# Spreading eight norms' roots over the partitions: a trip through DRAM in place of float32 identity products

## The chip, the cores and the metric

The kernel runs on the 8 cores of one Trainium2 chip, one program on all of them. Each core takes one prompt sequence (2048 positions) and 16 of the 128 sample sequences (8 positions each, so 128 columns). The metric is the device time in microseconds (us) of the slowest core; lower is better.

## The reference, cut to what matters

Two trunk layers, each with a mixer and a convolutional feed-forward block (ConvFFN). Ahead of each of the four stands an RMSNorm over the 1024 features of a position, scaled and shifted by a conditioning vector; a last RMSNorm makes the output.

```python
def rmsnorm(x, g):
    xf = x.astype(jnp.float32)
    y = xf * lax.rsqrt(jnp.mean(xf * xf, axis=-1, keepdims=True) + EPS)
    return (y * g.astype(jnp.float32)).astype(x.dtype)
...
        h = rmsnorm(x, norm_mix[l]) * (1 + sc1) + sh1
        ...
        x = x + g1 * mix
        h = rmsnorm(x, norm_ffn[l]) * (1 + sc2) + sh2
        up, nffn = causal_dwconv(h @ ffn_up[l], ffn_prev[l], ffn_conv_w[l], ffn_conv_b[l])
        ga, va = jnp.split(up, 2, axis=-1)
        x = x + g2 * ((jax.nn.gelu(ga) * va) @ ffn_down[l])
    y = rmsnorm(x, norm_final)
```

The root is one number for each position. Everything here stands with features on the 128 partitions and positions along the row, so each root has to be there in all 128 partitions.

## The kernel before, in words

The residual is held in SBUF in float32 as two streams: A is positions 0 to 1023 (`xa`) and the 128 sample columns (`xs_t`), B is positions 1024 to 2047 (`xb`). The program is eight stages, one block for one stream each: m0A, m0B (mixer of layer 0), f0A, f0B (its ConvFFN), m1A, m1B, f1A, f1B. A ConvFFN stage is one with 22 rounds j of up-projection (PE), convolution taps (VectorE, `Y<-E`), gelu (ScalarE) and product (`R<-Y`), with the down-projection units of it and of the stage before put between them; what PE makes for a unit, VectorE adds to the residual from PSUM.

While a stage runs, the norm that the next block of the *other* stream needs is fed in between. Its steps are a list (`STEPS_A`, `STEPS_B`, `STEPS_F`), and `feed_table` deals the list over the stage's feed calls; every engine makes the same calls at the same places of its own program and does what is its own of each step. `None` is a step in which nothing is done, so it is distance. The steps of a norm:

- `sq`, `sqs`: ScalarE squares the residual, in bf16.
- `sums`: PE adds them over the features, so that `pN` has a column of 128 positions for each of 8 (or, with the samples, 9) columns c; VectorE adds epsilon into `rs` (128 x 9), and GpSimd raises `rs` to the power -0.5 (`rs<-rs,nh`). Partition t, column c is the root of position 128 c + t.
- `bcast`: PE multiplies each column of `rs`, broadcast over 128 columns, with a float32 identity (`spread`), which gives the root of every position in all partitions, in one of the three PSUM pairs `pp` (of 1024 columns, taken in turn by all work of PE), and for the samples in `pN`.
- `rcopy`: ScalarE copies them into `rstd` (128 x 1152) and sets the PSUM pair free.
- `aps0`, `aps1`: VectorE applies root, scale and shift to the samples, in three instructions of 1024 columns. `ap`: for each half and each of 8 feature blocks VectorE multiplies 512 columns of the residual by scale and root (`bg<-xa,mod,rstd`), and ScalarE adds the shift into `ha` or `hb`, the next block's input. `fin`, `fins`: the last norm's output, straight into `ha<-xa,par_t,rstd`, which SP stores.

The opening (first norm of stream A) and the ending (last norm of stream B) do the same with code of their own, and `rstd` is used in the opening too.

SP's queue issues loads and stores of activations in the order of its program and waits in it; GpSimd's queue issues the weights' loads, each when its slot of seven is free. PE's weights `w_ada` (the conditioning) are loaded a piece at a time in m0A to m1A.

Of the kernel before, what the change touches and what calls it, by code (L numbers as in the profile page):

```python
# [36 lines left out]
STEPS_A = SQ_STEPS + ["sqs", None, None, "sums", None, None, None, None, "bcast", "rcopy", None, "aps0", "aps1"] + AP_STEPS  # L37
STEPS_B = SQ_STEPS + [None, None, "sums", None, None, None, None, "bcast", "rcopy", None] + AP_STEPS
STEPS_F = SQ_STEPS + ["sqs", None, None, "sums", None, None, None, None, "bcast", "rcopy", None] + \
# [97 lines left out]
def make_plan():  # L137
# [7 lines left out]
    def feed(s, f):  # L145
        steps, pieces = f.next()
        for x in steps:
            if x == "sums":
                pl.small(("sums", s))
            elif x == "bcast":  # L150
                pl.pair(("bcast", s))
                if s in ("m0B", "f0B", "m1B", "f1B"):
                    pl.small(("bcast", s))
        for l, p in pieces:
            ada(l, p)
            pl.tick()
# [197 lines left out]
def build_program():  # L354
# [19 lines left out]
    bs1_d = din("bs1", [1, D])  # L374
    wada_d = din("w_ada", [2, 24, 128, 2048])
# [70 lines left out]

    ops_out = [sem(f"ops_out{g}") for g in range(4)]
# [53 lines left out]

    def rst(ti):
        return rstd_t[:, ti * 512:ti * 512 + (512 if ti < 2 else 128)]
# [44 lines left out]
    NORMS = ("m0A", "m0B", "f0A", "f0B", "m1A", "m1B", "f1A", "f1B")  # L548
    NST = {"m0A": 1, "m0B": 0, "f0A": 1, "f0B": 0, "m1A": 1, "m1B": 0, "f1A": 1, "f1B": 0}
# [110 lines left out]
    def pe_program(e):  # L660
# [58 lines left out]
        def feed(s, f):  # L719
            steps, pieces = f.next()  # L720
            st = NST[s]
            for x in steps:
                if x == "sums":
                    small(("sums", s))
                    e.wait_ge(sq_made, SQ0[s] + 8)
                    last = sums(st, 0)
                    e.wait_ge(sq_made, SQ0[s] + (17 if st == 0 else 16))
                    last = sums(st, 1)
                    if st == 0:
                        last = sums(st, 2)  # L730
                    last.then_inc(pn_full, 1)
                elif x == "bcast":
# [320 lines left out]
    def act_program(e):  # L1053
# [277 lines left out]
        def opening():  # L1331
# [8 lines left out]
            act(rst(0), PP[n % 3][:, 0:512], AF.Copy).then_inc(rst_made, 1)  # L1340
# [3 lines left out]
            act(rst(1), PP[n % 3][:, 512:1024], AF.Copy).then_inc(pp_free[n % 3], 1)  # L1344
# [33 lines left out]
    def dve_program(e):  # L1378
# [8 lines left out]
        def root_in(key, c0, n):  # L1387
# [42 lines left out]
        def feed(s, f):  # L1430
# [3 lines left out]
            for x in steps:  # L1434
                if x == "sums":
                    root_in(("sums", s), 0, 9 if st == 0 else 8)
                elif x == "aps0":
                    e.wait_ge(*freed(("bcast", s)))
                    e.wait_ge(pn_free, pl.pn[("bcast", s)] + 1)
# [4 lines left out]
                elif x == "fins":  # L1444
                    e.wait_ge(ha_made, HA0[s])
                    e.wait_ge(pn_free, pl.pn[("bcast", s)] + 1)
# [5 lines left out]
                elif x[0] == "ap":  # L1452
# [3 lines left out]
                    if st == 1 and ti == 0 and k0 == 0:  # L1456
                        e.wait_ge(*freed(("bcast", s)))
                    if st == 0 and ti == 0 and k0 == 0:
                        e.wait_ge(hs_made, HS0[s] + 1)
                    for k in (k0, k0 + 1):  # L1460
                        n = ti * 8 + k
                        e.wait_ge(ha_made, HA0[s] + max(n - 3, 0))
                        stt(bg_t[:, k % 4, :], xseg(st, k, ti * 512, 512), modp(sc + k), rst(ti), ALU.mult,
                            ALU.mult).then_inc(bw_made, 1)
                elif x[0] == "fin":
                    _, ti, k0 = x
                    if ti == 0 and k0 == 0:
# [279 lines left out]
        def opening():  # L1747
            def scale_x(ti, ks):
                for k in ks:
                    tt(xb_t[:, ti, k, :], xa_t[:, ti, k, :], rst(ti), ALU.mult).then_inc(xr_made, 1)  # L1750

            ada(0, 0)
            root_in(("sums", "open0"), 0, 4)
# [3 lines left out]
            root_in(("sums", "open1"), 4, 5)  # L1757
# [412 lines left out]
    def sp_program(e):  # L2170
# [43 lines left out]
        def mixer0(s, st):  # L2214
            if st == 0:
# [43 lines left out]
        def mixer1(s, st):  # L2259
            if st == 0:  # L2260
# [7 lines left out]
                store(osg_d[:, :], E[2][:, 0:1024], osg_out)  # L2268

# [140 lines left out]
```

## Time and profile before

| what | value |
|---|---|
| time, median of 3 runs | 1536.23 us (1535.91 to 1536.95) |
| the profiled execution, its own time | 1536.94 us |
| its span, slowest core (core 5) | 1535.4 us |
| spans of the 8 cores | 1524.4 to 1535.4 us |
| granted TensorE clock, mean of the core | 0.979 |
| PE, VectorE, ScalarE, GpSimd busy | 93%, 68%, 52%, 22% |
| share of the chain that ended last | PE 74%, ScalarE 7%, VectorE 7%, DMA 6%, issue 5% |

The span is the time from a core's first to its last instruction; what is timed lies about 1.5 us around it. A busy share is an average over stages that differ. The chain is followed back from the last instruction through what released each. PE is matmul, PEld its weight loads; L664 is the one line by which all matmuls are written, L1382 and L1385 are VectorE's two helpers, so the tile's names tell instructions apart.

### The profile page before, as it was taken

To read this page: it belongs to the slowest core of one execution; us is meant where nothing else is said; L and a number is where in the kernel's file an instruction comes from. 1 tells how busy PE (TensorE), PEld (TensorE's weight loads), DVE (VectorE), ACT (ScalarE), POOL (GpSimd) and SP (SyncE) were. 2 spreads that over 40 slices of the span, in tenths; PEclk is the share of its full clock that TensorE was granted. 3 is DMA by queue.
4 is the path that set the end of the run, shared out by engine and by line. 5 is a ranking of instruction groups with operands and counts; after the bars stand their busy time and mean duration, and the time that the engine had idled before them with its cause. 6 is when DMAs were issued, how large, how long until landed. Compare 5 with 4: busy or idle time off the path is not lost.

```text
span 1535.4 us, 27105 instructions; the slowest of 8 cores (1524.4 to 1535.4 us)
## 1 busy us (share of the span) xinstructions
PE 1434.3 (93%) x9294; PEld 748.5 (49%) x9294; DVE 1036.7 (68%) x1061; ACT 799.8 (52%) x978; POOL 338.3 (22%) x773
## 2 busy tenths in 40 slices
PE   1777998999999999999998999999999999999996
PEld 1434553445555544454456566544454544444444
DVE  1755557667679777759755533666767877767886
ACT  3344145557466555746545515546737663665453
POOL 2202112122223312223213002112222231222120
PEclk9978999999999999999999999999999999999998
DMA  9929647655549644456634733445444534445623
GB/s 215 213 75 156 115 70 117 119 102 92 104 88 150 106 79 85 86 90 107 108 67 71 137 51 56 80 81 97 78 74 78 94 65 82 78 72 121 135 49 111
DMA packets 62251, 151.71 MB, mean 99 GB/s; under 512 B 12962, under 2 KB 27938, under 8 KB 61604
## 3 DMA queue, kind: packets, MB, share of 16 engines
q0 software_dynamic: 33984, 120.34, 47.4%
q1 hardware_dynamic: 28132, 29.64, 6.3%
q8 instruction: 76, 1.25, 0.3%
q14 instruction: 59, 0.48, 0.1%
HBM read 252.42 MB, written 17.85 MB: 176 GB/s over the span
## 4 chain that ended last, share of the span: by engine, by line
PE 74%; ACT 7%; DVE 7%; DMA 6%; issue 5%; POOL 1%; DVEq 0%; ACTq 0%; SPq 0%; POOLq 0%
PE pp L664 68%; PE pS L664 4%; DMA wsl<-w_ada 4%; ACT Y L1055 4%; DVE Y L1382 3%; ACT E L1055 2%; PE pN L664 2%; ACT hb L1055 1%; DVE R L1385 1%; DVE Y L1385 1%; DMA xa<-xp 1%; DMA R<-stp 1%; ACT ha L1055 1%; DMA yp<-ha 0%; DVE ha L1382 0%
## 5 line engine op out<-in xcount | busy, mean ns | idle before, releaser
L1382 DVE SCALAR_TENSOR_TENSOR Y<-E,par_t,Y 128x1184 f32<-128x1184 f32 (+1 forms) x368 | 502.2, 1367 | 236.5 <-ACT Y L1055 181.1
L664 PE MATMUL pp<-ha,wsl 128*128 128x512 bf16 (+1 forms) x1840 | 430.4, 385 | 2.4 <-DVE xa L1382 1.0
L664 PE MATMUL pp<-R,wsl 128*128 128x512 bf16 (+2 forms) x1928 | 421.6, 375 | 0.7 <-DVE xb L1382 0.7
L664 PE MATMUL pp<-hb,wsl 128*128 128x512 bf16 x1792 | 403.2, 384 | 7.2 <-DVE xb L1382 5.9
L1055 ACT ACTIVATE E<-pp 128x1024 f32<-128x1024 f32 x192 | 196.2, 1023 | 310.3 <-PE pp L664 301.2
L664 PEld LDWEIGHTS pp<-R,wsl 128*128 128x128 bf16 x1928 | 185.2, 98 | 211.4 <-issue 1.1
L1055 ACT ACTIVATE Y<-E,par_t 128x1184 f32<-128x1184 f32 (+1 forms) x184 | 240.6, 1308 | 86.1 <-DVE E L1385 28.4
L664 PEld LDWEIGHTS pp<-hb,wsl 128*128 128x128 bf16 x1792 | 175.5, 99 | 219.9 <-issue 19.2
L664 PEld LDWEIGHTS pp<-ha,wsl 128*128 128x128 bf16 x1840 | 177.2, 100 | 196.8 <-issue 18.9
L1857 POOL COPY cffn<-E 128x2 f32<-128x2 f32 x176 | 86.2, 490 | 436.8 <-ACT E L1055 436.8
L1385 DVE TENSOR_TENSOR R<-Y 128x1184 bf16<-128x1184 f32 (+1 forms) x86 | 112.2, 1305 | 6.1 <-ACT Y L1055 5.3
L1055 ACT ACTIVATE Y<-Y 128x1184 f32<-128x1184 f32 (+1 forms) x88 | 97.9, 1112 | 17.4 <-DVE Y L1382 17.3
L1382 DVE SCALAR_TENSOR_TENSOR xa<-pp,mod,xa 128x1024 f32<-128x1024 f32 x64 | 79.8, 1279 | 31.6 <-PE pp L664 31.6
L1382 DVE SCALAR_TENSOR_TENSOR xb<-pp,mod,xb 128x1024 f32<-128x1024 f32 (+3 forms) x80 | 83.4, 1066 | 23.7 <-PE pp L664 23.7
L1055 ACT ACTIVATE Y<-pp 128x1024 f32<-128x1024 f32 x33 | 33.5, 1014 | 102.4 <-PE pp L664 72.9
L1853 POOL DMA_DIRECT2D wsl<-ffn_up x88 | 46.9, 533 | 179.3 <-PE pp L664 84.0
L664 PE MATMUL pS<-ha,wsl 128*128 128x128 bf16 x896 | 70.1, 223 | 9.0 <-ACT E L1055 6.1
L664 PEld LDWEIGHTS pS<-ha,wsl 128*128 128x128 bf16 x896 | 58.3, 99 | 35.2 <-issue 19.1
L664 PE MATMUL pN<-sc_t,wsl 128*128 128x17 bf16 x768 | 26.8, 172 | 46.9 <-DMA wsl<-w_ada 39.5
L1055 ACT ACTIVATE E<-pS 128x128 f32<-128x128 f32 x92 | 24.4, 265 | 79.2 <-PE pS L664 73.2
L1055 ACT ACTIVATE hb<-xb 128x512 bf16<-128x512 f32 (+2 forms) x88 | 46.6, 580 | 25.5 <-DVE xb L1382 25.5
L664 PEld LDWEIGHTS pN<-sc_t,wsl 128*128 128x128 bf16 x768 | 25.6, 97 | 59.7 <-issue 53.5
(114 smaller groups left out, 1002.2 us busy)
## 6 DMA issues: line engine op xcount, KB each, us to landing
wsl<-ffn_up POOLq DMA_DIRECT2D x88, 512.0 KB, 5.6
wsl<-w_ada POOLq DMA_DIRECT2D x48, 512.0 KB, 9.8
wsl<-ffn_down POOLq DMA_DIRECT2D x32, 448.0 KB, 5.5
wsl<-w_in POOLq DMA_DIRECT2D x16, 512.0 KB, 11.8
wsl<-w_out POOLq DMA_DIRECT2D x16, 512.0 KB, 6.9
wsl<-ffn_down POOLq DMA_DIRECT2D x16, 512.0 KB, 5.6
wsl<-w_uv POOLq DMA_DIRECT2D x16, 512.0 KB, 6.3
o_ffn_s<-E SPq DMA_DIRECT2D x88, 80.0 KB, 4.1
```

Of the source, the lines that this page charges most:

```text
L664: last = e.matmul(out, lhsT=l, rhs=r, start=start and i == 0, stop=stop and i == len(terms) - 1)
L1055: return e.activation(out=out, in_=in_, func=func, **kw)
L1382: return e.scalar_tensor_tensor(out=out, in0=in0, scalar=scalar, in1=in1, op0=op0, op1=op1)
L1385: return e.tensor_tensor(out=out, in0=in0, in1=in1, op=op)
L1853: e.dma_start(out=wsl[slot][:, 0:n], in_=src).then_inc(w_full[slot], 16)
L1857: return e.tensor_copy(out=out, in_=in_)
```

## The change

Eight fed-in norms spread their roots in another way. After GpSimd has made `rs`, SP stores it to a DRAM tensor `root` (128 rows of 9 float32), waits for the store, and loads it back into `rstd`: all 1152 numbers, 4608 bytes in one run, into each of the 128 partitions. The steps `bcast` and `rcopy` are gone; `rput` stands two steps behind `sums` and `rget` three behind `rput`, where `bcast` stood, with as many steps in the list as before. In the mixer stages, where SP makes no feed calls, store and load are put between its other stores.

As DRAM keeps a row of `rs` together, position 128 c + t comes to lie at t * 9 + c of `rstd`. The readers get a view: for each column c the 128 positions with a step of nine float32. The opening still uses products and copies, and its three copies write in that order. The load of `rstd` waits until the norm before has used it. In SP's program `hist_load(1, 0)` moves from ahead of f0B to behind it.

```diff
-STEPS_A = SQ_STEPS + ["sqs", None, None, "sums", None, None, None, None, "bcast", "rcopy", None, "aps0", "aps1"] + AP_STEPS
+STEPS_A = SQ_STEPS + ["sqs", None, None, "sums", None, "rput", None, None, "rget", None, None, "aps0", "aps1"] + AP_STEPS
...
+    root_d = nc.dram_tensor("root", [8, 128, 9], F32, kind="Internal").ap()
...
+    rst_v = rstd_t[:, :].rearrange("p (t c) -> p c t", c=9)
+
     def rst(ti):
-        return rstd_t[:, ti * 512:ti * 512 + (512 if ti < 2 else 128)]
+
+        return rst_v[:, 8, :] if ti == 2 else rst_v[:, ti * 4:ti * 4 + 4, :]
+
+    def blocks(ap):
+        return ap.rearrange("p (c t) -> p c t", t=128)
...
-                elif x == "bcast":
-                    pp, full = pair(("bcast", s))
-                    e.wait_ge(rs_made, RS0[s] + 1)
-                    for c in range(8):
-                        last = spread(pp[:, c * 128:c * 128 + 128], c)
-                    last.then_inc(full, 1)
-                    if st == 0:
-                        small(("bcast", s))
-                        spread(pN[:, 384:512], 8).then_inc(pn_full, 1)
...
-                elif x == "rcopy":
-                    n = pl.pr[("bcast", s)]
-                    e.wait_ge(pp_full[n % 3], n // 3 + 1)
-                    act(rstd_t[:, 0:1024], PP[n % 3][:, :], AF.Copy).then_inc(pp_free[n % 3], 1)
-                    if st == 0:
-                        e.wait_ge(pn_full, pl.pn[("bcast", s)] + 1)
-                        act(rstd_t[:, 1024:1152], pN[:, 384:512], AF.Copy).then_inc(pn_free, 1)
...
                     if st == 1 and ti == 0 and k0 == 0:
-                        e.wait_ge(*freed(("bcast", s)))
+                        e.wait_ge(root_in[NI[s]], 16)
...
-                        stt(bg_t[:, k % 4, :], xseg(st, k, ti * 512, 512), modp(sc + k), rst(ti), ALU.mult,
+                        stt(blocks(bg_t[:, k % 4, :]), blocks(xseg(st, k, ti * 512, 512)), modp(sc + k), rst(ti), ALU.mult,
                             ALU.mult).then_inc(bw_made, 1)
...
-                    tt(xb_t[:, ti, k, :], xa_t[:, ti, k, :], rst(ti), ALU.mult).then_inc(xr_made, 1)
+                    tt(blocks(xb_t[:, ti, k, :]), blocks(xa_t[:, ti, k, :]), rst(ti), ALU.mult).then_inc(xr_made, 1)
...
+        def root_put(s):
+            e.wait_ge(rs_made, RS0[s] + 1)
+            store(root_d[NI[s]], rs_t[:, :], root_out[NI[s]])
+
+        def root_get(s):
+            i = NI[s]
+            e.wait_ge(root_out[i], 16)
+            if i == 0:
+                e.wait_ge(xr_made, 16)
+                e.wait_ge(hs_made, 1)
+            else:
+                e.wait_ge(bw_made, BW0[s])
+            load(rstd_t[:, :], root_d[i].rearrange("p c -> (p c)").unsqueeze(0).to_broadcast([128, 1152]), root_in[i])
```

PE's instructions in stage m0A, before and then after: the norm of m0A is fed in here, `pN<-ones_bf,hb` are its sums, `pN<-Y` and `pp<-Y` belong to the pooling map.

```order
33 L664 MATMUL pp<-ha,wsl 128x512 x16
34 L664 MATMUL pN<-ones_bf,hb 128x1 x64
35 L664 MATMUL pS<-ha,wsl 128x128 x8
...
38 L664 MATMUL pp<-ident,rs 128x128 x8
39 L664 MATMUL pN<-Y,wsl 128x128
40 L664 MATMUL pp<-Y,wsl 128x512 x2
```

```order
32 L671 MATMUL pp<-ha,wsl 128x512 x16
33 L671 MATMUL pN<-ones_bf,hb 128x1 x64
34 L671 MATMUL pS<-ha,wsl 128x128 x8
...
37 L671 MATMUL pp<-ha,wsl 128x512 x16
38 L671 MATMUL pN<-Y,wsl 128x128
39 L671 MATMUL pp<-Y,wsl 128x512 x2
```

The eight float32 products are gone, and the PSUM pair that they took goes to the pooling map; the rest stands in its old order.

SP's queue in the same stage and m0B, before and then after (`o_pool_s`, `o_sconv_s`: outputs of the samples' carried rows; `hist`: the ConvFFN's rows).

```order
8 L2177 DMA o_pool_s<-R 128x368 x4
9 L2177 DMA o_sconv_s<-E 128x160 x4
10 L2174 DMA hist<-stf 128x64
11 L2177 DMA o_pool_p<-cpool 128x60
```

```order
8 L2170 DMA o_pool_s<-R 128x368 x4
9 L2170 DMA o_sconv_s<-E 128x160
10 L2170 DMA root<-rs 128x9
11 L2167 DMA rstd<-root 128x1152
12 L2170 DMA o_sconv_s<-E 128x160 x3
13 L2167 DMA hist<-stf 128x64
14 L2170 DMA root<-rs 128x9
15 L2167 DMA rstd<-root 128x1152
16 L2170 DMA o_pool_p<-cpool 128x60
```

Store and load of m0A's roots stand behind the first of four stores of `o_sconv_s`, those of m0B's ahead of its first store.

## Rows read from the trace of the kernel before

**Rows 1.** The page: busy time, share and instructions of PE.

```profile
PE 1434.3 (93%) x9294; PEld 748.5 (49%) x9294; DVE 1036.7 (68%) x1061; ACT 799.8 (52%) x978; POOL 338.3 (22%) x773
```

**Rows 2.** The page: chain that ended last, shares of the span by engine.

```profile
PE 74%; ACT 7%; DVE 7%; DMA 6%; issue 5%; POOL 1%; DVEq 0%; ACTq 0%; SPq 0%; POOLq 0%
```

**Rows 3.** Tile of the identity: durations in ns (least, median, most), first and last start.

```profile
L664 PE MATMUL pp<-ident,rs x152: 272/275/560, 28.3 to 1528.2; 128*128 128x128 f32 x152
L664 PE MATMUL pN<-ident,rs x10: 275/275/421, 39.9 to 1387.4; 128*128 128x128 f32 x10
```

**Rows 4.** Timeline of stage m1B (start, us, engine), from root to first use.

```profile
951.22 1.84 POOL L1861 TENSOR_TENSOR rs<-rs,nh 128x9 f32<-128x9 f32 x1
958.98 1.95 PE L664 MATMUL pp<-ident,rs 128*128 128x128 f32 x16
...
963.89 1.02 ACT L1055 ACTIVATE rstd<-pp 128x1024 f32<-128x1024 f32 x1
965.25 1.23 DVE L1385 TENSOR_TENSOR bg<-xs_t,rstd 128x1024 f32<-128x1024 f32 x1
```

**Rows 5.** Timeline, the same in stages m0A and m0B: root made, first use.

```profile
104.00 1.67 POOL L1861 TENSOR_TENSOR rs<-rs,nh 128x8 f32<-128x8 f32 x1 [5.99 <-DVE rs L1389]
118.79 1.41 DVE L1382 SCALAR_TENSOR_TENSOR bg<-xb,mod,rstd 128x512 f32<-128x512 f32 x2 [2.31 <-ACT rstd L1055]
220.87 1.83 POOL L1861 TENSOR_TENSOR rs<-rs,nh 128x9 f32<-128x9 f32 x1 [12.05 <-DVE rs L1389]
232.82 1.22 DVE L1385 TENSOR_TENSOR bg<-xs_t,rstd 128x1024 f32<-128x1024 f32 x1
```

**Rows 6.** DMA issues: count, KB each, median us to landing.

```profile
R<-gv SPq DMA_DIRECT2D x1, 512.0 KB, 7.0
o_ffn_p<-cffn SPq DMA_DIRECT2D x2, 44.0 KB, 1.7
o_sconv_p<-csc SPq DMA_DIRECT2D x1, 4.0 KB, 8.1
```

**Rows 7.** Groups of VectorE by form: busy us, mean ns of one.

```profile
L1382 DVE SCALAR_TENSOR_TENSOR xa<-pp,mod,xa 128x1024 f32<-128x1024 f32 x64 | 79.8, 1279 | 31.6 <-PE pp L664 31.6
L1382 DVE SCALAR_TENSOR_TENSOR bg<-xb,mod,rstd 128x512 f32<-128x512 f32 x64 | 44.6, 746 | 2.5 <-ACT rstd L1055 2.3
L1385 DVE TENSOR_TENSOR R<-R 128x352 f32<-128x352 f32 x4 | 2.2, 544 | 4.8 <-POOL R L1857 4.1 <-DVE Y L1385 0.7
```

**Rows 8.** Windows where `rstd` is read: length; busy PE, PEld, DVE, ACT, POOL; clock, DMA, GB/s.

```profile
31.10:54.80 23.70, 14.77 (x168) 9.10 (x169) 16.71 (x36) 10.91 (x18) 4.39 (x7) 1.00 1.04 171
118.80:143.40 24.60, 15.38 (x174) 8.46 (x175) 17.43 (x29) 12.30 (x18) 3.95 (x9) 0.86 1.04 160
232.80:259.40 26.60, 21.13 (x126) 9.46 (x127) 19.83 (x29) 13.45 (x19) 5.13 (x10) 0.87 0.96 153
463.70:497.30 33.60, 33.25 (x284) 18.07 (x283) 32.41 (x46) 21.66 (x29) 11.08 (x23) 1.00 1.00 160
709.80:744.20 34.40, 31.18 (x187) 14.61 (x186) 33.54 (x43) 20.67 (x26) 11.13 (x17) 1.00 0.70 121
857.10:876.70 19.60, 19.60 (x174) 11.53 (x173) 16.03 (x27) 13.54 (x22) 2.11 (x4) 1.00 0.75 127
965.20:983.20 18.00, 18.00 (x109) 9.14 (x108) 17.74 (x23) 12.57 (x18) 1.05 (x2) 1.00 0.37 63
1185.60:1217.60 32.00, 30.99 (x188) 15.71 (x187) 30.88 (x36) 21.91 (x29) 7.42 (x16) 1.00 0.44 77
1395.00:1405.20 10.20, 8.94 (x43) 3.89 (x41) 10.20 (x14) 2.27 (x2) 3.70 (x5) 1.00 0.76 200
1429.40:1441.90 12.50, 9.45 (x42) 3.98 (x41) 12.44 (x15) 3.51 (x4) 2.30 (x6) 0.94 0.78 197
```

**Rows 9.** Timeline of PE: in m0A, and the first matmul of f1A.

```profile
122.43 0.55 PE L664 MATMUL pN<-sc_t,wsl 128*128 128x17 bf16 x16 [3.76 <-DMA wsl<-w_ada]
986.67 0.61 PE L664 MATMUL pS<-ha,wsl 128*128 128x128 bf16 x8
```

More of the change, by code:

```diff
@@ L36 @@
 AP_STEPS = [("ap", ti, k) for ti in range(2) for k in range(0, 10, 2)]
-STEPS_A = SQ_STEPS + ["sqs", None, None, "sums", None, None, None, None, "bcast", "rcopy", None, "aps0", "aps1"] + AP_STEPS
-STEPS_B = SQ_STEPS + [None, None, "sums", None, None, None, None, "bcast", "rcopy", None] + AP_STEPS
-STEPS_F = SQ_STEPS + ["sqs", None, None, "sums", None, None, None, None, "bcast", "rcopy", None] + \
+STEPS_A = SQ_STEPS + ["sqs", None, None, "sums", None, "rput", None, None, "rget", None, None, "aps0", "aps1"] + AP_STEPS
+STEPS_B = SQ_STEPS + [None, None, "sums", None, "rput", None, None, "rget", None, None] + AP_STEPS
+STEPS_F = SQ_STEPS + ["sqs", None, None, "sums", None, "rput", None, None, "rget", None, None] + \
     [("fin", ti, k) for ti in range(2) for k in range(0, 8, 2)] + ["fins"]
@@ L149, in feed @@
                 pl.small(("sums", s))
-            elif x == "bcast":
-                pl.pair(("bcast", s))
-                if s in ("m0B", "f0B", "m1B", "f1B"):
-                    pl.small(("bcast", s))
         for l, p in pieces:
@@ L445, in build_program @@
     wm_in, wb_in = sem("wm_in"), sem("wb_in")
+    root_out = [sem(f"root_out{i}") for i in range(8)]
+    root_in = [sem(f"root_in{i}") for i in range(8)]
     ops_out = [sem(f"ops_out{g}") for g in range(4)]
@@ L548, in build_program @@
     NORMS = ("m0A", "m0B", "f0A", "f0B", "m1A", "m1B", "f1A", "f1B")
+    NI = {s: i for i, s in enumerate(NORMS)}
     NST = {"m0A": 1, "m0B": 0, "f0A": 1, "f0B": 0, "m1A": 1, "m1B": 0, "f1A": 1, "f1B": 0}
@@ L1339, in opening @@
             e.wait_ge(ob_full, 1)
-            act(rst(0), PP[n % 3][:, 0:512], AF.Copy).then_inc(rst_made, 1)
+            act(rst(0), blocks(PP[n % 3][:, 0:512]), AF.Copy).then_inc(rst_made, 1)
             e.wait_ge(x_in[1], 16)
@@ L1385, in tt, with mean_in @@
             return e.tensor_tensor(out=out, in0=in0, in1=in1, op=op)
-        def root_in(key, c0, n):
+        def mean_in(key, c0, n):
             e.wait_ge(pn_full, pl.pn[key] + 1)
@@ L1435, in feed @@
                 if x == "sums":
-                    root_in(("sums", s), 0, 9 if st == 0 else 8)
+                    if NI[s] > 0:
+                        e.wait_ge(root_out[NI[s] - 1], 16)
+                    mean_in(("sums", s), 0, 9 if st == 0 else 8)
                 elif x == "aps0":
-                    e.wait_ge(*freed(("bcast", s)))
-                    e.wait_ge(pn_free, pl.pn[("bcast", s)] + 1)
+                    e.wait_ge(root_in[NI[s]], 16)
                     e.wait_ge(ha_made, HA0[s])
@@ L1456, in feed @@
                     if st == 1 and ti == 0 and k0 == 0:
-                        e.wait_ge(*freed(("bcast", s)))
+                        e.wait_ge(root_in[NI[s]], 16)
                     if st == 0 and ti == 0 and k0 == 0:
@@ L1467, in feed @@
                     if ti == 0 and k0 == 0:
-                        e.wait_ge(*freed(("bcast", s)))
+                        e.wait_ge(root_in[NI[s]], 16)
                     for k in (k0, k0 + 1):
                         i = fin_out()
-                        stt(stg_a[:, i * 512:(i + 1) * 512], xseg(0, k, ti * 512, 512), par(P_NFIN + k), rst(ti), ALU.mult,
-                            ALU.mult).then_inc(fin_made, 1)
+                        stt(blocks(stg_a[:, i * 512:(i + 1) * 512]), blocks(xseg(0, k, ti * 512, 512)), par(P_NFIN + k), rst(ti),
+                            ALU.mult, ALU.mult).then_inc(fin_made, 1)
             for l, p in pieces:
@@ L1756, in opening @@
             scale_x(0, range(8))
-            root_in(("sums", "open1"), 4, 5)
+            mean_in(("sums", "open1"), 4, 5)
             ada(0, 2)
@@ L1782, in seg_root @@
                 c0, n = SEGS[si]
-                root_in(("sums", f"end{si}"), c0 // 128, n // 128)
+                if si == 0:
+                    e.wait_ge(root_out[7], 16)
+                mean_in(("sums", f"end{si}"), c0 // 128, n // 128)
             def seg_rows(si):
@@ L2183, in fin_store @@
             store(yp_d[:, k, st * 1024 + c0: st * 1024 + c0 + n], stg_a[:, i * 512:i * 512 + n], fs_out[i])
+        def root_put(s):
[10 more added lines that the diff above has]
+            load(rstd_t[:, :], root_d[i].rearrange("p c -> (p c)").unsqueeze(0).to_broadcast([128, 1152]), root_in[i])
         def feed(s, f):
             for x in f.next()[0]:
-                if x == "fins":
+                if x == "rput":
+                    root_put(s)
+                elif x == "rget":
+                    root_get(s)
+                elif x == "fins":
                     i = FINS[fins[0]][0]
@@ L2223, in mixer0 @@
                     store(oss_d[:, i, :], E[(i + 1) % 2][:, 1026:1186], oss_out[i % 2])
-            else:
+                    if i == 0:
+                        root_put(s)
+                        root_get(s)
+            else:
+                root_put(s)
+                root_get(s)
                 e.wait_ge(cp_made, 8)
@@ L2268, in mixer1 @@
                 store(osg_d[:, :], E[2][:, 0:1024], osg_out)
+            root_put(s)
+            root_get(s)
         def ending():
@@ L2284, in sp_program @@
         ffn("f0A", 0)
+        ffn("f0B", 1)
         hist_load(1, 0)
-        ffn("f0B", 1)
         mixer1("m1A", 0)
+        mixer1("m1B", 1)
         ffn("f1A", 0)
```

6 lines of the change are left out of this document (2 added, 4 removed).

## The prediction

> **What bounds the kernel now.** I read the page's first part and its chain first. PE is busy for 1434.3 us of 1535.4 [rows 1], and 74% of the chain that ended last runs through PE [rows 2]: what is taken off PE is nearly all time saved, and what makes PE wait is nearly all time lost. An average tells nothing of a stage, so I read next the ten stretches in which `rstd` is used [rows 8]. Each row gives the length and then the busy time of PE, PEld, DVE. The reader is to see two kinds. In the opening and the mixer stages m0A and m0B VectorE is idle for 7.0, 7.2 and 6.8 us of its stretch. In the ConvFFN stages and m1B it is not: 32.41 of 33.60, 33.54 of 34.40, 17.74 of 18.00, 30.88 of 32.00, and in the two stretches of f1B 10.20 of 10.20 and 12.44 of 12.50. There PE and VectorE are both full, and one more microsecond of VectorE has nowhere to go. That is where this change has to be judged, since it takes work from PE and alters how VectorE reads.
>
> **What is taken off PE.** Tile `ident` gives 275 ns for one float32 product by its record [rows 3], but they are pipelined: the eight products of one norm (16 records) take 1.95 us together [rows 4]. Eight norms give 8 x 1.95 = 15.6 us. Four of them also have the samples' product, two records of 275 ns that overlap [rows 3]; I put 0.2 us for each, 0.8 in all. Sum 16.4 us. In m0A it brings nothing: after the products PE waits there 3.76 us for a `w_ada` load [rows 9], at a DMA share of 1.04 in the stretch [rows 8], and it would only wait sooner. That leaves 16.4 - 1.95 = 14.4 us. The other seven have no such wait of PE behind them that would take more than a part, so I count them whole.
>
> **What is taken off ScalarE and PSUM.** Eight copies of 1.02 us [rows 4] and four of the samples' columns. ScalarE's busy time is far under the length in every stretch [rows 8], so I count nothing. One PSUM pair less is asked for, in turn, per norm: this helps PE run ahead, and I keep it inside the cover that I assume below.
>
> **What the DMAs cost.** The root must come later by a store of 4.5 KB and a load of 576 KB, in series. No row shows either. The nearest for the store are 44 KB in 1.7 us and 4 KB in 8.1 us; for the load 512 KB in 7.0 us [rows 6], so some 7.9 us for 576 KB, and no DMA in sight takes under 1.7 us. In series that is 3.4 to 16.0 us. I take 10, the middle: the load's bytes are sure, and of the store's two rows neither is nearer, more bytes in less time. The room is from the end of the power to the first use: in m0A 118.79 - 105.67 = 13.1 us and in m0B 232.82 - 222.70 = 10.1 us [rows 5], in m1B 965.25 - 953.06 = 12.2 us [rows 4], and in the other five it is longer. With 10 us the root is in time everywhere, and the term is 0. If it were late, VectorE would stand at the first multiply with the residual's adds from PSUM behind it in its program, and PE would wait for the pairs that those set free. SP's queue is held while it waits for `rs` and for its own store; behind it in m0A stand the stores of `o_sconv_s`, in f0A and f1A one `o_ffn_s` and the next `hist` load. In the list `rput` has two steps and `rget` three more to stand on, so I expect both waits to be over when SP comes to them: 0. The moved `hist` load feeds f1A only: 0.
>
> By the Trainium skill, DMA: Bandwidth & Descriptors, Anatomy of one DMA, a DMA has about 2 us fixed and its bytes at 436 GB/s; as an estimate from that page, store and load would be 2.0 + 3.4 = 5.4 us, inside the bounds and also in time.
>
> **What the new order of `rstd` costs.** Every reader now takes each root 36 bytes behind the last. From 512 to 1024 columns the instruction grows from 746 to 1279 ns, so 1.04 ns an element [rows 7]. Nothing in the trace reads single elements at such a step. The nearest row is `R<-R` of 352 columns, 16 runs of 22 with a gap behind each: 544 ns, no more than the slope allows [rows 7]. So the lower end is 0. But there 22 neighbours stand behind each jump and here none does, and that row can't speak for a jump at each element. The upper end that I take is a second step per element, 512 x 1.04 = 0.53 us. Between them I take 0.40 us, three quarters, since the row of runs tells that jumps as such are cheap when neighbours follow, and here that excuse is gone. It meets 16 instructions in each of eight norms and 16 in the opening, and five of the samples' with twice the columns, 0.8 us: 57.6 + 4.0 = 61.6 us more of VectorE. By stage 6.4 us (m0A, f0A, m1A, f1A) or 7.2 (opening, m0B, f0B, m1B, f1B).
>
> The Trainium skill speaks against this change here: Vector Engine (DVE) Microarchitecture Reference, 5.2 Measured stream behaviour on trn2, has a port at full rate only for runs of two or more adjacent words, and 1.73 in place of 1.05 ns a column when one source jumps at each element. As an estimate from that page it is 0.35 us for 512 columns, and the term below would be some 26 us in place of 30. No run here shows it yet.
>
> **How much of that PE feels.** From each stretch of rows 8 the idle time of VectorE is what can take it up; where the idle time is a wait for others (opening, m0A, m0B) I count half of it. The overrun: opening 7.2 - 3.5 = 3.7; m0A 6.4 - 3.6 = 2.8; m0B 7.2 - 3.4 = 3.8; f0A 6.4 - 1.2 = 5.2; f0B 7.2 - 0.9 = 6.3; m1A 6.4 - 3.6 = 2.8; m1B 7.2 - 0.3 = 6.9; f1A 6.4 - 1.1 = 5.3; f1B 7.2 - 0.1 = 7.1. PE is ahead of VectorE by at most the three PSUM pairs. Where PE isn't waiting yet (f0A, m1A, f1A: busy nearly the whole length) I let that hide 2.5 us, and 1 us in m0A, m0B, f0B and f1B, where its busy time already falls short. In m1B the last multiply ends at 983.2, and the next block's first matmul stands at 986.67 [rows 9], with a shift by ScalarE between: 2 us of cover, since f1A can't start before its input is whole. In the opening nothing covers. So 3.7 + 1.8 + 2.8 + 2.7 + 5.3 + 0.3 + 4.9 + 2.8 + 6.1 = 30.4 us.
>
> **Sum.** The profiled execution took 1536.9 us: 1536.9 - 14.4 + 30.4 = 1552.9. It lies 0.7 above the median of the runs, so 1552 is the forecast: slower by 1.0%.
>
> **Rivals.** *The step costs nothing* (18%). Then only the gain is left: 1536.2 - 14.4 = 1522. For it speaks the row of runs; against it that it has neighbours. This is the case on the other side, and it decides at the point where the overruns come under 14.4 us, which by the working above is a price near 0.25 us an instruction.
>
> *The step costs half as much, or PE's lead covers more* (20%). At 0.20 us a stage has 3.2 or 3.6 us more. f0A, m1A, f1A and m0A are covered; opening, m0B, f0B, m1B and f1B keep 0.1 to 2.5 us each, some 8 in all: 1536.2 - 14.4 + 8 = 1530. Against it: VectorE is at 96 to 100% in five of ten stretches.
>
> *The step costs more than a second pass* (7%), 0.75 us an instruction. The stretches have no more idle time to give, so all of the additional 0.35 us comes through: 144 x 0.35 + 5 x 0.7 = 54 us, 1606. The same section of the Trainium skill has 2.5 ns a column for two sources that step 24 words, which as an estimate is 0.74 us; here one source steps 9.
>
> *The root comes late as well* (10%). At 16 us from store and load it is 2.9 us late in m0A, 5.9 in m0B, 3.8 in m1B, 12.6 in all on top of the forecast: 1565. The DMA share of 0.96 to 1.04 in m0A and m0B speaks for it [rows 8]; against it, the load can be issued before that stretch's weights are.
>
> **The numbers.** The forecast has 45%, with a range of its own of 1542 to 1562. A measurement of this kernel can tell about 0.2%, 3 us, from no change. Faster: 18% and 12 of the 20 of the second rival, 30%. Same: 7% of that rival. Slower: 63%. The range has to reach down into the first rival's 1522 and up over the late root; 1521 to 1580 leaves out a part of the first and all of the third.
>
> **What the profile after would show.** `bg<-xb,mod,rstd` near 1150 ns, where 746 stands now; if it stays, the main term is 0. PE's time before `pp` matmuls with VectorE as the releaser grows in f0B, m1B to f1A and f1B. No `ident` in the eight stages and PE's busy time less by 16. A landing of `rstd<-root` under 8 us, and no wait of VectorE for it. The prediction is wrong if the readers are as fast as before, if PE's lead covers far more than 2.5 us, or if the first multiply of a stage waits for the load.

## The result and the profile after

| | before | after |
|---|---|---|
| time, median, 4 runs of each | 1536.59 us | 1591.86 us |
| the profiled execution | 1536.94 us | 1593.17 us |
| span, slowest core (5 in both) | 1535.4 us | 1591.6 us |
| spans of the 8 cores | 1524.4 to 1535.4 us | 1579.6 to 1591.6 us |
| granted TensorE clock, mean | 0.979 | 0.965 |

The ratio of the times is 1.037 (95% interval 1.030 to 1.044). The change makes the kernel slower by 3.7%, and the time lies above the range of the prediction, 1521 to 1580. In some executions, of any of these kernels, the cores of one die show a lower granted clock and the time is some per cent longer: the ratios here and below leave these out, the medians do not.

The page of after, busy time of each engine and the chain that ended last; they answer to [rows 1, 2].

```profile
PE 1434.3 (90%) x9158; PEld 736.7 (46%) x9158; DVE 1095.1 (69%) x1061; ACT 794.2 (50%) x966; POOL 342.8 (22%) x773
...
PE 63%; DVE 13%; ACT 8%; DMA 8%; issue 7%; POOL 1%; DVEq 0%; ACTq 0%; SPq 0%; POOLq 0%
```

136 matmul records are gone, VectorE has 58 us more work in the same number of instructions, and its share of the chain went from 7 to 13%, that of DMA from 6 to 8%. PE's busy time did not fall: there are fewer instructions, but the granted clock is lower.

Tile `rstd` of after by form: durations in ns (least, median, most), first and last start; the first row answers to [rows 7].

```profile
L1373 DVE SCALAR_TENSOR_TENSOR bg<-xb,mod,rstd x64: 1115/1140/1165, 120.7 to 1267.6; 128x512 f32<-128x512 f32 x64
...
L1376 DVE TENSOR_TENSOR xb<-xa,rstd x16: 1045/1074/1087, 30.6 to 56.3; 128x512 f32<-128x512 f32 x16
...
L1376 DVE TENSOR_TENSOR bg<-xs_t,rstd x5: 1989/1996/2018, 59.3 to 1496.8; 128x1024 f32<-128x1024 f32 x5
```

Every reader of `rstd` is slower: 746 ns has become 1140, so 0.39 us for 512 columns. The other two forms stood at 687 and 1218 ns in before. The copies of ScalarE that write `rstd` in the opening went from 597 to 1078 ns.

Now the way of the roots. The timeline of after in stage m0A, from the power to the first use, answers to [rows 5]:

```profile
108.31 1.67 POOL L1854 TENSOR_TENSOR rs<-rs,nh 128x8 f32<-128x8 f32 x1 [5.99 <-DVE rs L1380]
110.05 0.33 SPq L2170 DMA_DIRECT2D root<-rs  x1
112.99 0.33 SPq L2167 DMA_DIRECT2D rstd<-root  x1
120.70 1.12 DVE L1373 SCALAR_TENSOR_TENSOR bg<-xb,mod,rstd 128x512 f32<-128x512 f32 x1
```

The load is issued 2.9 us after the store, and VectorE's first multiply has no wait in brackets: in time. So it is in six of the eight stages. The same rows in m1A:

```profile
854.12 1.65 POOL L1854 TENSOR_TENSOR rs<-rs,nh 128x8 f32<-128x8 f32 x1
856.79 0.37 SPq L2170 DMA_DIRECT2D o_sgv<-E  x1
857.26 1.35 SPq L2170 DMA_DIRECT2D root<-rs  x1
873.04 0.32 SPq L2167 DMA_DIRECT2D rstd<-root  x1
884.28 1.12 DVE L1373 SCALAR_TENSOR_TENSOR bg<-xb,mod,rstd 128x512 f32<-128x512 f32 x1 [14.56 <-DMA rstd<-root]
```

And in m1B, which answers to [rows 4]:

```profile
981.25 1.84 POOL L1854 TENSOR_TENSOR rs<-rs,nh 128x9 f32<-128x9 f32 x1
983.16 0.32 SPq L2170 DMA_DIRECT2D root<-rs  x1
994.30 0.32 SPq L2167 DMA_DIRECT2D rstd<-root  x1
1005.09 2.00 DVE L1376 TENSOR_TENSOR bg<-xs_t,rstd 128x1024 f32<-128x1024 f32 x1 [13.05 <-DMA rstd<-root]
```

Here SP can issue the load only 15.8 and 11.1 us after it issued the store, since the store of 4.5 KB takes that long. The load then needs 11 us, and VectorE stands for 14.6 and 13.1 us. The DMA issues of after between 855 and 885 us (count, KB each, us to landing) show what it shares the engines with:

```profile
wsl<-w_uv POOLq DMA_DIRECT2D x5, 512.0 KB, 15.9
rstd<-root SPq DMA_DIRECT2D x1, 576.0 KB, 11.1
...
o_sgv<-E SPq DMA_DIRECT2D x1, 512.0 KB, 12.9
root<-rs SPq DMA_DIRECT2D x1, 4.5 KB, 15.7
```

PE's waits in after (us in total, times, longest):

```profile
PE pp L671 <- DVE R L1376: 16.0, 4, 11.7
PE pp L671 <- DVE xb L1373: 15.9, 6, 6.5
PE pS L671 <- DVE R L1376: 14.6, 3, 13.3
```

In before the one for `xb` was 6.5 us, and PE has no wait for VectorE with `R` among its larger ones. The longest of the two with `R`, 11.7 us in m1B and 13.3 in m1A, are the two late loads handed on to PE. The growth of the one for `xb` is the slower VectorE: in e1 below, where only the step is gone, it is back at 7.0. Last, the stretches of after that follow the two waits (length; busy PE, PEld, DVE, ACT, POOL; clock, DMA, GB/s), as [rows 8] has them for before:

```profile
884.20:905.70 21.50, 17.79 (x124) 9.71 (x124) 21.27 (x25) 13.42 (x21) 1.58 (x3) 0.82 0.32 51
1005.00:1030.10 25.10, 15.59 (x78) 6.95 (x78) 24.80 (x23) 12.90 (x18) 2.66 (x6) 0.81 0.19 32
```

VectorE now fills both. In before the granted clock was 1.00 in both; now it averages 0.82 and 0.81, so PE runs part of each at 1.2 instead of 2.4 GHz. Before the first of them PE had little to do: from 873.0 to 884.2 it was busy for 0.6 of 11.2 us.

To put a place to the 56.2 us, I take the start of the power `rs<-rs,nh` in each stage of core 5, which all kernels have. From one to the next after took longer than before by: opening (to m0A's power) 4.3; m0A 2.8; m0B -3.5; f0A 3.4; f0B 7.2; **m1A 15.8; m1B 17.1**; f1A 3.5; f1B 5.5 us. More than half lies in the two stages with the late load.

### The profile page after: what moved, and what is told of

The parts are those of the page before. It is cut to its first block, busy times and chain, and to the rows that moved or that the text cites. A ratio compares the mean times of both kernels' runs of the same rounds, so it can differ in the third digit from the quotient of the medians.

```text
span 1591.6 us, 26834 instructions; the slowest of 8 cores (1579.6 to 1591.6 us)
## 1 busy us (share of the span) xinstructions
PE 1434.3 (90%) x9158; PEld 736.7 (46%) x9158; DVE 1095.1 (69%) x1061; ACT 794.2 (50%) x966; POOL 342.8 (22%) x773
## 4 chain that ended last, share of the span: by engine, by line
PE 63%; DVE 13%; ACT 8%; DMA 8%; issue 7%; POOL 1%; DVEq 0%; ACTq 0%; SPq 0%; POOLq 0%
PE pp L671 58%; PE pS L671 4%; ACT Y L1053 4%; DVE Y L1373 3%; DMA wsl<-w_ada 3%; DVE bg L1373 3%; ACT E L1053 2%; DMA root<-rs 2%; DVE R L1376 2%; PE pN L671 1%; DMA rstd<-root 1%; ACT hb L1053 1%; DVE xb L1376 1%; DVE ha L1373 1%; DVE Y L1376 1%
## 5 line engine op out<-in xcount | busy, mean ns | idle before, releaser
L671 PE MATMUL pp<-ha,wsl 128*128 128x512 bf16 (+1 forms) x1840 | 437.1, 389 | 10.9 <-DVE xa L1373 7.2
L671 PE MATMUL pp<-hb,wsl 128*128 128x512 bf16 x1792 | 408.7, 388 | 29.6 <-DVE xb L1373 15.3
L671 PE MATMUL pS<-ha,wsl 128*128 128x128 bf16 x896 | 70.5, 224 | 25.3 <-DVE R L1376 14.6
L1373 DVE SCALAR_TENSOR_TENSOR bg<-xb,mod,rstd 128x512 f32<-128x512 f32 x64 | 69.8, 1139 | 14.7 <-DMA rstd<-root 14.6
L1053 ACT ACTIVATE hb<-xb 128x512 bf16<-128x512 f32 (+2 forms) x88 | 46.6, 580 | 25.5 <-DVE xb L1373 25.5
```

The costliest lines, as they stand in the source:

```text
L671: last = e.matmul(out, lhsT=l, rhs=r, start=start and i == 0, stop=stop and i == len(terms) - 1)
L1053: return e.activation(out=out, in_=in_, func=func, **kw)
L1373: return e.scalar_tensor_tensor(out=out, in0=in0, scalar=scalar, in1=in1, op0=op0, op1=op1)
```

## The experiments

All were timed against the kernel before in the same session, whose median was 1536.8 to 1538.1 us. Two theories stood at first: that the step of 36 bytes costs nearly all of it, or that the late root does.

**e1: the slow readers alone undone.** After, but every reader takes `rstd` as one run. The kernel leaves out the order of the positions: each product takes the root of another one.

```diff
     def rst(ti):
-        return rst_v[:, 8, :] if ti == 2 else rst_v[:, ti * 4:ti * 4 + 4, :]
+        return rstd_t[:, ti * 512:ti * 512 + (512 if ti < 2 else 128)]
     def blocks(ap):
-        return ap.rearrange("p (c t) -> p c t", t=128)
+        return ap
```

> The changed kernel, but VectorE reads rstd as one contiguous run (and the opening's copies write it so). Products of a position are then made with the root of another one; instructions, sizes, waits and DMAs are those of the changed kernel. Theory 1 (two causes: the step of 36 bytes costs some 44 us of the end, the late root of m1A and m1B some 26, products gone give back 14): about 1592 - 44 = 1548 us, bg<-xb,mod,rstd back at 746 ns, VectorE's waits for rstd<-root still near 28 us. Theory 2 (the late root costs most, VectorE's lead hides most of the step): 1577 us or more.

Measured: 1550.57 us, 1.008 (1.005 to 1.010). The instruction is back at 744 ns, and VectorE's waits for DMA in e1 are those of after:

```profile
DVE bg L1373 <- DMA rstd<-root: 14.8, 1, 14.8
DVE bg L1376 <- DMA rstd<-root: 12.4, 1, 12.4
```

So the step costs 1591.9 - 1550.6 = 41.3 us (42.4 if each kernel is set against the before of its own session), and the trip through DRAM without it is still slower than the products.

**e2: the step alone added.** Before, with `rstd` in the order of after, written so by ScalarE's copies.

```diff
-                    act(rstd_t[:, 0:1024], PP[n % 3][:, :], AF.Copy).then_inc(pp_free[n % 3], 1)
+                    act(rst_v[:, 0:8, :], blocks(PP[n % 3][:, :]), AF.Copy).then_inc(pp_free[n % 3], 1)
...
-                        stt(bg_t[:, k % 4, :], xseg(st, k, ti * 512, 512), modp(sc + k), rst(ti), ALU.mult,
+                        stt(blocks(bg_t[:, k % 4, :]), blocks(xseg(st, k, ti * 512, 512)), modp(sc + k), rst(ti), ALU.mult,
```

> The kernel before, with rstd alone in the new order: products and copies stay, the copies write with a step of 36 bytes and all readers read with it. No DMA of roots. Theory 1: the step alone costs some 44 us, and the copies of ScalarE get longer (1.08 in place of 0.60 us for 512 columns in the opening), so 1582 us. Theory 2: VectorE's lead hides most, 1550 us.

Measured: 1582.25 us, 1.028 (1.023 to 1.032): 44.5 us, with no DMA in it. The two rows of tile `rstd` in e2:

```profile
L1387 DVE SCALAR_TENSOR_TENSOR bg<-xb,mod,rstd x64: 1117/1136/1172, 127.3 to 1255.6; 128x512 f32<-128x512 f32 x64
...
L1060 ACT ACTIVATE rstd<-pp x10: 1076/1988/2040, 31.3 to 1426.8; 128x1024 f32<-128x1024 f32 x8, 128x512 f32<-128x512 f32 x2
```

The readers cost what they cost in after. ScalarE's copies of 1024 columns are 1 us slower too (1988 against 1002 ns), which is likely the rest between 41 and 44.5, though no run has these copies alone. Taken off and put on, the step is worth about the same.

**e3: m1A and m1B by products again.** After, with the late root taken away and the step kept.

```diff
+VIA_PE = ('m1A', 'm1B')
...
+                elif x == "bcast":
+                    pp, full = pair(("bcast", s))
...
+                elif x == "rcopy":
+                    n = pl.pr[("bcast", s)]
+                    e.wait_ge(pp_full[n % 3], n // 3 + 1)
+                    act(rst_v[:, 0:8, :], blocks(PP[n % 3][:, :]), AF.Copy).then_inc(pp_free[n % 3], 1)
```

> The changed kernel, with the norms fed in m1A and m1B spread by products and copies again (in the new order of rstd); the six others go through DRAM. Theory 1: the waits of 14.6 and 13.1 us are gone and the products of two stages come back: 1592 - 26 + 4 = 1570 us. Theory 2: 1547 us, since the late root would be the main cost.

Measured: 1568.6 and 1569.8 us in the two executions that count, too few for an interval. No wait of VectorE for `rstd<-root` is left. This is 22.7 us under after: both stages' waits, less the products that came back.

**e4: who holds up the store in m1A.** After, with m1A's store and load of the root ahead of the 512 KB store of `o_sgv`.

```diff
+                root_put(s)
+                root_get(s)
...
-            root_put(s)
-            root_get(s)
+            else:
+                root_put(s)
+                root_get(s)
```

> The changed kernel, with store and load of m1A's roots ahead of the 512 KB store of o_sgv in SP's queue, in place of behind it. If o_sgv is what makes the store of 4.5 KB take 15.7 us (it takes 11.0 us in m1B, where no such store stands ahead), the store falls to about 11 us or less and the end comes 5 to 10 us sooner, 1582 to 1587 us. If the weights' loads do it, as in m1B, the store keeps over 12 us and the time stays within 3 us of 1592.

Measured: 1582.12 us, 1.030 (1.024 to 1.036). SP's queue in m1A of e4:

```profile
870.31 0.35 SPq L2170 DMA_DIRECT2D root<-rs  x1
874.43 0.35 SPq L2167 DMA_DIRECT2D rstd<-root  x1
874.87 0.60 SPq L2170 DMA_DIRECT2D o_sgv<-E  x1
```

The store takes 4.1 us in place of 15.8, and m1A's wait falls from 14.6 to 4.4 us. The execution with this profile took 1596.6 us, the longest of four, but all 8 cores agree: the store took 12.0 to 16.8 us in after and 2.1 to 7.6 in e4. So in m1A it was mostly SP's own large store ahead. How it held up the small one stays open: with it gone from ahead, the DMA engines also had less to do while the root was stored, a DMA share of 0.68 (870.3 to 874.4 us of e4) in place of 1.00 (857.3 to 873.0 of after). The load did not gain: 13.6 us here, now just ahead of the large store, and 11.1 in after. In m1B nothing large of SP's is ahead, the store still took 11.4 us, and the wait stayed at 12.6. There the weights' loads are the likely cause; no run took them away.

**e8: both costs away.** e3 with e1's readers, and so again with the roots of other positions: what remains is six norms without products.

```diff
-        return rst_v[:, 8, :] if ti == 2 else rst_v[:, ti * 4:ti * 4 + 4, :]
+        return rstd_t[:, ti * 512:ti * 512 + (512 if ti < 2 else 128)]
```

> As e7_not_m1, but with the cheap store of 36-byte rows and contiguous readers, so each product is made with the root of another position. Tells the price of the transposed store: if this is 1527 and e7_not_m1 more than 3 us over it, the 1152 pieces come late in m0A or m0B; if both are alike the transposed store is hidden.

Measured: 1526.74 us, 0.992 (0.988 to 0.996), 10.0 us under before, where the interval allows 6 to 19. Its DMA issues:

```profile
rstd<-root SPq DMA_DIRECT2D x6, 576.0 KB, 4.8
root<-rs SPq DMA_DIRECT2D x6, 4.5 KB, 3.3
```

The gain of the products exists, and near the size that the prediction gave it: for these six norms 14.4 less 1.95 and 2.15 is 10.3 us. Measured from the start of the power in one stage to that in the next, with the median of the 8 cores, e8 is shorter than before by 0.2 us in m0A (the working had 0), by 2.7 in m0B, 2.0 in f0B and 2.0 in f1B (2.15 each), and by 1.5 in f0A and f1A (1.95 each). What is left of the way is to get the positions in order. Seven kernels tried that.

**e7, e6, e5: a store that transposes.** `root` as 9 rows of 128, each number of `rs` stored to its own place: 1152 pieces of 4 bytes. e7 leaves m1A and m1B to the products, e6 the mixer stages, e5 none.

```diff
-    root_d = nc.dram_tensor("root", [8, 128, 9], F32, kind="Internal").ap()
+    root_d = nc.dram_tensor("root", [8, 9, 128], F32, kind="Internal").ap()
...
-            store(root_d[NI[s]], rs_t[:, :], root_out[NI[s]])
+            e.dma_start(out=root_d[NI[s]].rearrange("c p -> p c"), in_=rs_t[:, :], allow_slow_non_contiguous=True).then_inc(root_out[NI[s]], 16)
```

> rstd contiguous in position order with right values: the store writes rs transposed into DRAM (9 rows of 128, so 1152 pieces of 4 bytes in place of 128 of 36), the load and the readers see plain order. m1A and m1B spread by products, the six others through DRAM. Theory 1 (step and late root were the only costs, the products of six stages give back some 9 to 12 us by the trace of e1_contig up to m1A): 1526 to 1529 us, faster than both kernels, if the transposed store lands within the 6 to 9 us that m0A and m0B leave. Theory 2 (the products were hidden work, or six DMAs disturb the weights): 1537 us.

> As e7_not_m1, with products in all four mixer stages; only f0A, f0B, f1A, f1B go through DRAM, where the root has 20 to 55 us of room. Theory 1: four stages give back 1.5 to 2 us each, 1529 to 1531 us. Theory 2: 1537 us.

> All eight norms through DRAM with the transposed store, contiguous readers, right values: the changed kernel without the step. Theory 1: the late root of m1A and m1B stays, as in e1_contig (1549 us), and as 1152 pieces take longer beside the weights than 128, more than that: 1550 to 1560 us. If the store's time beside the weights does not depend on its pieces, 1549 us.

Measured: e7 1599.74 us, 1.039 (1.035 to 1.043); e6 1559.51, 1.013 (1.009 to 1.017); e5 1652.66, 1.074 (1.070 to 1.079). All three were missed by far. DMA issues of e7:

```profile
rstd<-root SPq DMA_DIRECT2D x6, 576.0 KB, 14.6
root<-rs SPq DMA_DIRECT2D x6, 4.5 KB, 16.7
```

VectorE waits for the load three times, 25.5, 21.4 and 15.0 us. e7 and e8 load the same bytes into the same stages; only the store differs, and that costs 73 us. The store takes 16.7 us instead of 3.3, and the load behind it 14.6 instead of 4.8. The expectation had not reckoned with the second, and why it is so stays open.

**e9, e10: the order made by PE.** The sums take every eighth position as PE's weights, so that a row of `rs` is 8 neighbouring positions and is stored as one run of 32 bytes; the samples' column still goes as 128 pieces of 4 bytes. e9 leaves m1A and m1B to the products, e10 none.

```diff
+                last = gemm(pN[:, c:c + 1], [(H[st][:, k, 0:1024].rearrange("p (t c) -> p c t", c=8)[:, c, :], ones_bf[:, 0:1])
+                                             for k in range(8)])
...
+            store(root_d[i, 0:1024].rearrange("(p c) -> p c", c=8), rs_t[:, 0:8], root_out[i])
+            if NST[s] == 0:
+                store(root_d[i, 1024:1152].rearrange("(p c) -> p c", c=1), rs_t[:, 8:9], root_out[i])
```

> Right values with cheap store and contiguous readers: for the norms that go through DRAM PE takes every eighth position for a column of the sums (weights read with a step of 8 bf16), so that partition t, column c is position 8 t + c and a row-wise store of 128 x 8 (pieces of 32 bytes) is already in position order; the samples' column is a second store of 128 pieces of 4 bytes. m1A and m1B by products. Theory 1: as e8_contig_not_m1, 1527 us, plus what 64 weight loads with a step and the second store cost; 1526 to 1531 us, faster than both kernels. If loads with a step are slow on PE (say 0.1 us each, 6 us a norm in six norms), 1550 us or more.

> As e9_natural for all eight norms: the changed kernel's idea without its step. Theory 1: the late root of m1A and m1B costs what e1_contig has over e8_contig_not_m1 (22 us), so 1549 us, and some more in m1B, where the samples' store is added beside the weights.

Measured: e9 1573.49 us, 1.022 (1.021 to 1.024); e10 1603.87, 1.042 (1.040 to 1.044). Missed as well. The DMA issues of e9 hold a comparison within one run:

```profile
rstd<-root SPq DMA_DIRECT2D x3, 576.0 KB, 12.7
rstd<-root SPq DMA_DIRECT2D x3, 512.0 KB, 5.5
root<-rs SPq DMA_DIRECT2D x6, 4.0 KB, 6.0
root<-rs SPq DMA_DIRECT2D x3, 0.5 KB, 14.7
```

All six norms store 4 KB in runs of 32 bytes, 6.0 us in the median, and the three without samples load in 5.5. Those with samples add 0.5 KB in pieces of 4 bytes, which take 14.7, and their load takes 12.7. VectorE waits 18.7 and 6.6 us for it. The profiled spans of e9 and e8 differ by 44.2 us (1572.4 and 1528.2), and these two waits make 25.3. The expectation named a second cost, and the trace has it: PE is busy with the sums for 17.0 and 15.8 us (streams A and B) in place of 10.4 and 9.3, so 13.1 more, as its weights are read with a step. How much of either reaches the end was not tested apart, and some 6 us are left over.

**e11, e12: the order made by ScalarE.** The cheap store of after; the load goes into an idle buffer, and ScalarE copies from there into `rstd` in the order of positions. e11 does so in the four ConvFFN stages, e12 in m0A and m0B too; the rest goes by products.

```diff
+                elif x == "rsort":
+                    e.wait_ge(root_in[NI[s]], 16)
...
+                    act(rstd_t[:, 0:1024].rearrange("p (c t) -> p c t", t=128), raw_v[:, 0:8, :], AF.Copy).then_inc(raw_read, 1)
```

> Right values with the cheap store of 36-byte rows and contiguous readers: the load goes into the idle bg buffer, and ScalarE copies it from there, reading with the step, into rstd in position order (one instruction of 1024 columns, some 2.0 us by the trace of e2_stride, and 0.45 us for samples). Only f0A, f0B, f1A, f1B go through DRAM; products in the four mixer stages. Theory 1: the step costs where VectorE reads it 16 times and not where ScalarE reads it once, and products of four stages give back 1.5 to 2 us each: 1529 to 1532 us, faster than both kernels. Theory 2 (the gain needs the copies gone, too): 1535 to 1538 us.

> As e11_ffn_sort, with m0A and m0B through DRAM as well. Theory 1: e8_contig_not_m1 (1526.7 us) plus up to 2 us where the copy of 2.0 us stands in m0A and m0B, whose root has only 10 to 13 us of room: 1527 to 1531 us. If the added copy makes it late there, 1532 us or more.

Measured: e11 1537.58 us, 1.000 (0.998 to 1.003), no change where a few us of gain were expected. e12 1533.32 us, 0.994 (0.992 to 0.997), a little above its expectation, and the one that computes everything and beats both kernels. Its new copies (busy us, mean ns of one, idle before):

```profile
L1086 ACT ACTIVATE rstd<-bg 128x1024 f32<-128x1024 f32 x6 | 12.2, 2041 | 0.0
```

ScalarE pays the step once for a norm, 2.04 us, where VectorE paid it 16 times. e12 is 4.8 us under its before where e8 was 10.0 under. By the medians of the 8 cores from power to power, e12 is longer than e8 by 0.5 us in f0A, 1.1 in f0B, 0.5 in f1A and 3.6 in f1B, so the 5 us lie in the four ConvFFN stages, most of them in f1B. There VectorE stands 1.9 us for the new copy ahead of the first multiply of the last norm (0.7 in f0A and f1A), and in e8 it has no such wait. The same copy is why e11 gains nothing: against before it is 1.0, 1.1 and 1.0 us shorter in f0A, f0B and f1A, and 1.6 longer in f1B. That f1B loses more than it waits stays open.

## Why the prediction was wrong

The direction was right. The predicted time was 40 us short, by two terms of the sum: PE's lead over VectorE, which was to hide 11.5 us of the slower readers from f0A to f1B and hid nothing, and the late root, which was put at 0 and cost 27.9.

- **Taken off PE, 14.4 us: held, as far as e8 can tell.** It gives 10.0 for six norms where the working has 10.3. The products of all eight are gone. That PE's busy time would be less by 16 did not hold: 1434.3 us in both, as the clock fell to 0.965.
- **The price of the step, 0.40 us: held.** 0.394 for `bg<-xb,mod,rstd`, 0.387 for `xb<-xa`, 0.778 for the samples' 1024 columns; 60.8 us by these medians where 61.6 stood. A second pass was the wrong picture, and no row stood for three quarters of it: that the choice between 0 and 0.53 came so near is in part luck. Here the Trainium skill was nearly as good: for one source that jumps at each element, Vector Engine (DVE) Microarchitecture Reference, 5.2 Measured stream behaviour on trn2, has 1.73 in place of 1.05 ns a column, and says that small steps cost more than large ones. By that page the 512 columns would be 0.35 us more; the trace has 0.39.
- **What PE feels of it, 30.4 us: failed in size; 41.3 measured.** The mis-sized part is the cover by PE's lead. The table has the working's overrun, the same less PE's lead, and how much longer than e1 after is from power to power, by the median of the 8 cores.

| stretch | overrun | less PE's lead | measured |
|---|---|---|---|
| opening | 3.7 | 3.7 | 5.6 |
| m0A | 2.8 | 1.8 | 2.0 |
| m0B | 3.8 | 2.8 | 0.7 |
| f0A | 5.2 | 2.7 | 5.0 |
| f0B | 6.3 | 5.3 | 7.2 |
| m1A | 2.8 | 0.3 | 2.9 |
| m1B | 6.9 | 4.9 | 6.6 |
| f1A | 5.3 | 2.8 | 5.0 |
| f1B | 7.1 | 6.1 | 6.5 |
| sum | 43.9 | 30.4 | 41.5 |

  From f0A to f1B the overruns make 33.6 us and 33.2 were measured: VectorE's own idle time took up what the working gave it, and PE's lead nothing; why not is not shown. In the first three the forecast was off one by one and right in the sum, 8.3 and 8.3, which is luck. Single cores differ by several us in the opening and the mixer stages (m1B: 1.8 to 11.4), but f0A and f1A have 4.9 to 5.0 on any pair of cores. For f0A on core 5, of after and then of e1, columns as in [rows 8]:

```profile
409.46:664.57 255.11, 248.84 (x1586) 124.05 (x1584) 198.77 (x183) 146.95 (x163) 68.03 (x154) 1.00 0.57 99
```

```profile
398.01:648.18 250.17, 248.31 (x1586) 124.03 (x1584) 192.57 (x183) 146.60 (x163) 68.66 (x155) 1.00 0.59 101
```

  VectorE has 6.2 us more work there, the stretch is 4.9 us longer, and PE's busy time is the same within 0.6: PE stands and waits. In f0B four cores have 6.3 us, two 8.0 and two, core 5 among them, 9.2 to 9.3, more than the 7.1 that were added. The rows of core 5, of after and then of e1, show the rest:

```profile
664.57:854.12 189.55, 177.25 (x1092) 95.34 (x1090) 130.74 (x127) 97.09 (x114) 44.19 (x85) 0.96 0.50 88
```

```profile
648.18:828.46 180.28, 172.39 (x1092) 94.16 (x1090) 123.55 (x127) 96.69 (x114) 47.02 (x85) 0.99 0.52 91
```

  The same 1092 matmuls take 4.9 us longer at a granted clock of 0.96 than at 0.99. So there a PE that is kept waiting by VectorE here and there also runs some of its work at the lower level.
- **Store and load in 10 us, in time everywhere, term 0: failed.** The medians were 4.7 and 5.8 us, so 10.5, as taken. But the median does not decide. On core 5 the store took 1.4 us at best and 15.7 at worst, and together the two took 26.8 us in m1A and 21.6 in m1B, beyond the bound of 16. The Trainium skill's 2 us fixed and bytes at 436 GB/s (DMA: Bandwidth & Descriptors, Anatomy of one DMA) are its fit for DMAs issued by GpSimd, and these went out on SP's queue. As an estimate from that page they would be 5.4 us; the medians are twice that and m1A five times, so the measurement decides. By e1 and e8 the two late roots cost 1550.6 - 1526.7 = 23.8 us. By the medians of the cores 13.7 of it lie in m1A and 10.1 in m1B. That is after a gain that the working puts at 4.1 for two more norms off PE, so 27.9, close to the 27.6 us that VectorE stood.
- **SP's waits, 0: failed in part.** SP came to m1A's root with a 512 KB store of its own just issued. The prediction looked at what stands behind the root in SP's queue, not at what stands ahead of it (e4). The trace of before showed what that place costs. In m1A SP issued the same store at 842.56 us and a load of 32 KB at 843.02, and the small one landed after the large one (count, KB each, us to landing):

```profile
o_sgv<-E SPq DMA_DIRECT2D x1, 512.0 KB, 10.5
hist<-stf SPq DMA_DIRECT2D x1, 32.0 KB, 13.7
```

  The working took 4 KB in 8.1 us for its upper row, and so had its bound at 16.
- **The rival of the late root** had the right mechanism, with 10%, in the wrong stages: it feared m0A and m0B, where the DMA share is highest, took m1B for 3.8 us and left m1A out, where 15.6 us of room are less than its own 16. The shares of [rows 8] are those of the stretches after the first use. What had to be read is the stretch between power and first use; of before, in m1A, m1B, m0A and m0B, the last but one column is the DMA share:

```profile
841.50:857.10 15.60, 15.60 (x110) 9.23 (x109) 3.93 (x5) 4.82 (x7) 2.71 (x6) 0.95 1.01 180
953.10:965.20 12.10, 11.71 (x69) 6.69 (x68) 2.45 (x2) 3.13 (x4) 0.59 (x1) 0.89 1.05 193
105.70:118.80 13.10, 12.97 (x72) 6.85 (x70) 4.14 (x4) 5.12 (x7) 2.19 (x4) 0.86 0.15 26
222.70:232.80 10.10, 8.96 (x64) 5.06 (x62) 6.88 (x6) 4.78 (x7) 2.42 (x5) 1.00 0.01 2
```

  The DMA engines were full just where the root came late, and nearly idle in m0A and m0B. So the trace of before had both signs, the full engines and the large store ahead.
- **Three smaller sums** were off and move nothing in the forecast. With 0.35 us for 512 columns what PE feels comes to 23 us by the same working, not 26; the second rival, at 0.20 us, keeps 6 us, not 8; and the change breaks even at a price near 0.29 us, not 0.25.

With the measured terms: 1536.6 - 14.4 + 41.3 + 27.9 = 1591.4, against 1591.9 measured. It closes in part by construction, since the last two terms come from differences of the same kernels; the gain, checked by e8, is the piece that could have failed.

## What to carry to other kernels

Where a layout costs each reader a step at every element, count it against the path in full, less only the idle time of that engine in the same stretch: another engine's lead hid nothing here. Pay the step once, in one copy, on an engine with room. A transfer that a wait depends on must be judged by the slowest landing in its own stretch and by what its queue has issued just before it, not by a median; here 4.5 KB took 1.4 to 15.7 us. And a DMA that reorders numbers one by one was no way out here, as e5 to e7 show.

## What the runs showed of the hardware

- Stores in pieces of 4 bytes: 0.5 KB took 14.7 us (e9) and 4.5 KB 14.0, 16.7 and 34.2 us (e6, e7, e5), against 3.3 us for 4.5 KB in runs of 36 bytes (e8); all are medians. The load of the same tensor behind such a store took 12.3 to 19.3 us (e10, e6) instead of 4.8 (e8).
- ScalarE pays for a 36-byte step as well, on either side: 1988 ns writing (e2) and 2041 ns reading (e12) for 1024 columns, against 1002 ns for a copy without a step (before).
- PE's weight load does too. The sums' loads in e9, just over half of them with a step of 16 bytes (least, median, most in ns):

```profile
L685 PEld LDWEIGHTS pN<-ones_bf,ha x360: 95/163/168, 26.2 to 1399.0; 128*128 128x128 bf16 x180
```

and in before:

```profile
L664 PEld LDWEIGHTS pN<-ones_bf,ha x360: 95/96/151, 25.3 to 1371.7; 128*128 128x128 bf16 x180
```

The median went from 96 to 163 ns. The least, 95 ns, are the loads without a step. The loads overlap: 64 of these matmuls in a row took 1.74 us in e8 and 3.95 with the step in e9.
